# Tile 12 of a depthwise convolution: six of its 31 taps from TensorE to VectorE, and the statistics one z chunk later

**Trace summary.** The page is one execution under the profiler, slowest core; times in us unless marked ns, Lnnn a source line. Parts: engine busy times, 40 slices in busy tenths (PEclk is TensorE's granted clock), DMA queues, the critical chain, the costliest instruction groups (busy, mean ns, idle before and its releaser), DMA issues.

```text
span 884.3 us, 11806 instructions
## 1 busy us (share of the span) xinstructions
PE 857.7 (97%) x4059; PEld 712.7 (81%) x4059; DVE 606.3 (69%) x1077; ACT 399.4 (45%) x694; POOL 487.1 (55%) x272
## 2 busy tenths in 40 slices
PE   6999999999999999999899999999999999999996
PEld 5788888888888788788788788788888888877885
DVE  2899999999999859123723290158977878778207
ACT  3545444445653567420432443245655555555110
POOL 3577988886996562683744357133432433126432
PEclk9999999999999999999899999999999999999998
DMA  6232333330024322542143324322123230224312
GB/s 212 72 111 64 101 93 94 92 93 25 1 81 133 96 96 96 188 145 72 49 119 107 96 72 130 84 72 74 28 78 83 71 83 12 72 96 137 102 47 96
DMA packets 111399, 78.99 MB, mean 89 GB/s; under 512 B 14071, under 2 KB 98141, under 8 KB 111325
## 3 DMA queue, kind: packets, MB, share of 16 engines
q1 hardware_dynamic: 111356, 78.44, 29.9%
HBM read 71.87 MB, written 2.10 MB: 84 GB/s over the span
## 4 chain that ended last, share of the span: by engine, by line
PE 92%; DVE 2%; DMA 2%; SPq 1%; issue 1%; ACT 1%; POOL 0%; POOLq 0%; DVEq 0%; ACTq 0%
PE bank L1430 88%; PE bank L1695 1%; DMA pos_int<-in_positions_dram 1%; PE bank L1684 1%; PE bank L1685 1%; SPq L421 1%; DVE pt_lo L1369 0%; DVE res L1253 0%; DVE prob L1339 0%; DMA qr_stack<-qr_lo 0%; SPq L414 0%; ACT prob L990 0%; PE bank L1568 0%; PE bank L1622 0%; PE bank L1509 0%
## 5 line engine op out<-in xcount | busy, mean ns | idle before, releaser
L568 POOL TENSOR_TENSOR w_lo<-w_raw,w_hi 128x1024 fp32r<-128x1024 f32 x103 | 254.2, 2477 | 192.6 <-ACT w_hi L727 166.8
L1113 DVE SCALAR_TENSOR_TENSOR bank<-u,conv_w,bank 128x512 f32<-128x512 f32 x348 | 233.4, 746 | 0.9
L727 ACT ACTIVATE w_hi<-w_raw 128x1024 fp32r<-128x1024 f32 x103 | 107.0, 1054 | 119.1 <-PE bank L1430 62.0
L1430 PE MATMUL bank<-xt_hi,w_lo 128*128 128x512 f32 x384 | 154.0, 401 | 1.4 <-DVE xt_lo L1052 1.4
L1430 PE MATMUL bank<-xt_hi,w_hi 128*128 128x512 f32 x384 | 152.6, 397 | 0.0
L1430 PE MATMUL bank<-xt_lo,w_hi 128*128 128x512 f32 x384 | 152.5, 397 | 0.0
L1430 PEld LDWEIGHTS bank<-xt_hi,w_lo 128*128 128x128 f32 x384 | 73.1, 190 | 19.3 <-DVE xt_lo L1052 1.8
L1430 PEld LDWEIGHTS bank<-xt_lo,w_hi 128*128 128x128 f32 x384 | 73.2, 191 | 17.5 <-issue 0.5
L1430 PEld LDWEIGHTS bank<-xt_hi,w_hi 128*128 128x128 f32 x384 | 73.0, 190 | 17.1
L595 POOL TENSOR_TENSOR acc<-acc,tap_product 128x512 f32<-128x512 f32 x60 | 77.8, 1296 | 8.5 <-ACT tap_product L761 1.6
L677 POOL TENSOR_TENSOR bundle_lo<-bundle_raw,bundle_hi 128x1024 fp32r<-128x1024 f32 (+1 forms) x16 | 47.1, 2960 | 62.9 <-ACT bundle_hi L925 62.9
(11 more groups left out here) (198 smaller groups left out, 1854.8 us busy)
## 6 DMA issues: line engine op xcount, KB each, us to landing
w_raw<-in_a_w_in_dram SPq DMA_DIRECT2D x48, 512.0 KB, 3.7
w_raw<-in_b_w_in_dram SPq DMA_DIRECT2D x20, 512.0 KB, 3.6
w_raw<-in_a_w_out_dram SPq DMA_DIRECT2D x16, 512.0 KB, 3.9
w_raw<-in_b_w_out_dram SPq DMA_DIRECT2D x16, 512.0 KB, 3.6
bundle_raw<-in_b_w_uq_dram SPq DMA_DIRECT2D x16, 256.0 KB, 3.8
x_in<-in_x_dram SPq DMA_DIRECT2D x4, 512.0 KB, 6.5
res<-in_x_dram SPq DMA_DIRECT2D x4, 512.0 KB, 5.4
bundle_raw<-in_kv_w_uk_dram SPq DMA_DIRECT2D x8, 256.0 KB, 2.9
```

The costliest lines, as they stand in the source:

```text
L568: nc.gpsimd.tensor_tensor(w_lo[slot][:], w_raw[raw][:], w_hi[slot][:].bitcast(F32), ALU.subtract).then_inc(w_lo_ready, 1)
L727: nc.scalar.activation(w_hi[slot][:], w_raw[raw][:], ACT.Copy).then_inc(w_hi_ready, 1)
L1113: nc.vector.scalar_tensor_tensor(out=bank[CONV_BANK[slot]][:] if k < TAPS - 1 else acc[:, t, :], in0=u[:, t, k:k + SEQ], scalar=conv_w[:, ...
L1430: last = nc.tensor.matmul(out_ap, a, b, start=(start and n == 0 and m == 0), stop=(stop and n == len(parts) - 1 and m == 2))
```

**Starting point.**

- time, median of 3: 887.05 us (885.94 to 887.35)
- the profiled execution: 886.41 us, span 884.3 us
- TensorE busy: 857.7 us, 97%
- VectorE busy: 606.3 us, 69%
- ScalarE busy: 399.4 us, 45%
- GpSimd busy: 487.1 us, 55%
- chain that ended last: TensorE 92%

**Computes.**

```python
def conformer_conv_branch(h, w_in, b_in, conv_w, conv_b, norm_g, norm_b, w_out, b_out):
    proj = h @ w_in + b_in                      # (512, 1024) @ (1024, 6144)
    val, glu_gate, z = jnp.split(proj, 3, axis=-1)
    u = val * jax.nn.sigmoid(glu_gate)          # (512, 2048)
    u = lax.conv_general_dilated(               # each channel by itself, 31 taps
        u, conv_w[:, None, :], window_strides=(1,), padding=[(CONV_KERNEL - 1, 0)],
        dimension_numbers=('NWC', 'WIO', 'NWC'), feature_group_count=CONV_WIDTH) + conv_b
    u = jax.nn.silu(layer_norm(u, norm_g, norm_b))
    u = u * jax.nn.silu(z)
    return u @ w_out + b_out
```

**Patch.** Taps 25 to 30 of tile 12 leave TensorE. ScalarE adds the bias to the partial sum in its PSUM bank, and VectorE takes the tile as its last, with these six taps, on that bank. The lo part of tile 12's input gets a buffer of its own, so that u stays whole. The mean, the variance and the spread, and the squares, come one z chunk later; GpSimd computes 1/std ahead of the first lo split of the output projection's weights.

```diff
@@ -190,6 +190,7 @@
         val = [at(f"val{i}", reg_x, i * TILE, [P, SEQ]) for i in range(2)]
         sig = [at(f"sig{i}", reg_x, (2 + i) * TILE, [P, SEQ]) for i in range(2)]
         cu_hi = [at(f"cu_hi{i}", reg_x, 4 * TILE + 544 * i, [P, SEQ + PAD], F32R) for i in range(2)]
+        cu_lo0 = at("cu_lo0", reg_x, 4 * TILE + 1088, [P, SEQ + PAD], F32R)
         sq = [at(f"sq{i}", reg_x, place * TILE, [P, SEQ]) for i, place in enumerate((0, 1, 4, 5))]
         rstd_diag = at("rstd_diag", reg_x, 2 * TILE, [P, SEQ])
         xt_hi = at("xt_hi", reg_xt, 0, [P, KD, SEQ], F32R)
@@ -343,6 +344,11 @@
         MATRIX_TILES = (12, 13)
         MATRIX_BANK = (6, 3)
         TAP_GROUPS = tuple(range(8 * g, min(8 * g + 8, TAPS)) for g in range(4))
+        MATRIX_TAPS = (25, TAPS)
+
+        def group_taps(m, g):
+
+            return range(TAP_GROUPS[g][0], min(TAP_GROUPS[g][-1] + 1, MATRIX_TAPS[m]))
         SHARED_TILES = (3, 9)
         VECTOR_TILES = tuple(t for t in range(CT) if t not in MATRIX_TILES and t not in SHARED_TILES)
         shared_taps = [(t, k) for t in SHARED_TILES for k in range(TAPS)]
@@ -353,8 +359,8 @@
             return sum(1 for _, k in shared_taps[:n] if k > 0)
 
         SHARES_BEGIN = SHARED_TILES[0] + 2
-        MEAN_AT, VAR_AT, SPREAD_AT = 10, 13, 14
-        SQUARES = {13: range(0, 8), 14: range(8, CT)}
+        MEAN_AT, VAR_AT, SPREAD_AT = 11, 14, 15
+        SQUARES = {14: range(0, 8), 15: range(8, CT)}
         GATE_BANK = (4, 5, 6)
         RSTD_BANK = 7
         VSUM_BANK = 6
@@ -598,7 +604,7 @@
             def conv_matrices(m, g):
 
 
-                lo, hi = TAP_GROUPS[g][0], TAP_GROUPS[g][-1] + 1
+                lo, hi = group_taps(m, g)[0], group_taps(m, g)[-1] + 1
                 n = hi - lo
                 if m == 0:
                     pool.wait_ge(taps_hi_ready, 1)
@@ -612,7 +618,8 @@
 
             def conv_input_lo(m):
                 pool.wait_ge(cu_hi_ready, m + 1)
-                nc.gpsimd.tensor_tensor(u_lo[:, MATRIX_TILES[m], :], u[:, MATRIX_TILES[m], :],
+                lo = cu_lo0[:] if MATRIX_TAPS[m] < TAPS else u_lo[:, MATRIX_TILES[m], :]
+                nc.gpsimd.tensor_tensor(lo, u[:, MATRIX_TILES[m], :],
                                         cu_hi[m][:].bitcast(F32), ALU.subtract).then_inc(cu_lo_ready, 1)
 
             for t in range(CT):
@@ -638,10 +645,9 @@
                 for n in z_taps(i):
                     add_product(n)
                 add_odd_squares(SQUARES.get(i, ()))
-            split_lo(OUT0, OUT0 % 2, OUT0 % SLOTS)
-
             pool.wait_ge(var_ready, 1)
             nc.gpsimd.tensor_tensor(rstd_cols[:], var_cols[:], minus_half[:], ALU.pow).then_inc(rstd_cols_ready, 1)
+            split_lo(OUT0, OUT0 % 2, OUT0 % SLOTS)
 
             def rstd_of_row(n, r):
 
@@ -765,7 +771,7 @@
 
                 if m == 1:
                     act.wait_ge(diag_used, g + 1)
-                for k in TAP_GROUPS[g]:
+                for k in group_taps(m, g):
                     column = MATRIX_TILES[m] * TAPS + k
                     nc.scalar.activation(
                         diag_lo[:, k, :], ident[:], ACT.Copy, scale=conv_w_lo[:, column:column + 1].bitcast(F32)
@@ -778,7 +784,8 @@
             def keep_conv(m):
                 t = MATRIX_TILES[m]
                 act.wait_ge(*((diag_used, len(TAP_GROUPS)), (pe_conv_done, 1))[m])
-                nc.scalar.activation(acc[:, t, :], bank[MATRIX_BANK[m]][:], ACT.Identity,
+                out = bank[MATRIX_BANK[m]][:] if MATRIX_TAPS[m] < TAPS else acc[:, t, :]
+                nc.scalar.activation(out, bank[MATRIX_BANK[m]][:], ACT.Identity,
                                      bias=vec[:, V_CONVB + t:V_CONVB + t + 1]).then_inc(pe_conv_kept, 1)
 
 
@@ -1087,7 +1094,7 @@
 
             CONV_BANK, SUM_BANK = (4, 5), 7
             SECOND_BEGINS = 14
-            OTHERS_AT = TAPS * len(VECTOR_TILES) - 12
+            OTHERS_AT = TAPS * len(VECTOR_TILES) + TAPS - MATRIX_TAPS[0] - 12
 
             def add_to_csum(t, n):
 
@@ -1098,37 +1105,42 @@
                     nc.vector.tensor_tensor(bank[SUM_BANK][:] if n < CT - 1 else csum[:], bank[SUM_BANK][:],
                                             acc[:, t, :], ALU.add).then_inc(csum_done, 1)
 
-            def one_tap(t, k, slot, before):
+            def one_tap(t, k, inner, before):
 
                 column = t * TAPS + k
                 if k == 0:
                     dve.wait_ge(u_ready, t + 1)
                     if t >= 5:
                         dve.wait_ge(rope_ready, 2)
-                    nc.vector.tensor_scalar(bank[CONV_BANK[slot]][:], u[:, t, 0:SEQ], conv_w[:, column:column + 1],
+                    nc.vector.tensor_scalar(inner[:], u[:, t, 0:SEQ], conv_w[:, column:column + 1],
                                             vec[:, V_CONVB + t:V_CONVB + t + 1], ALU.mult, ALU.add
                                             ).then_inc(tap_done, 1)
                 else:
-                    dve.wait_ge(tap_done, before)
+                    if k == MATRIX_TAPS[0] and t == MATRIX_TILES[0]:
+                        dve.wait_ge(pe_conv_kept, 1)
+                    else:
+                        dve.wait_ge(tap_done, before)
                     nc.vector.scalar_tensor_tensor(
-                        out=bank[CONV_BANK[slot]][:] if k < TAPS - 1 else acc[:, t, :], in0=u[:, t, k:k + SEQ],
-                        scalar=conv_w[:, column:column + 1], in1=bank[CONV_BANK[slot]][:],
+                        out=inner[:] if k < TAPS - 1 else acc[:, t, :], in0=u[:, t, k:k + SEQ],
+                        scalar=conv_w[:, column:column + 1], in1=inner[:],
                         op0=ALU.mult, op1=ALU.add).then_inc(tap_done, 1)
 
             def convolve():
 
 
-                coming = list(VECTOR_TILES)
+                coming = list(VECTOR_TILES) + [MATRIX_TILES[0]]
                 running, taken, last_of = [None, None], [0, 0], [0, 0]
                 whole, done, summed, slot, others = [], 0, 0, 0, True
                 while coming or running != [None, None]:
                     if running[slot] is None and coming and (slot == 0 or done >= SECOND_BEGINS):
-                        running[slot], taken[slot] = coming.pop(0), 0
+                        running[slot] = coming.pop(0)
+                        taken[slot] = MATRIX_TAPS[0] if running[slot] == MATRIX_TILES[0] else 0
                     if running[slot] is not None:
                         t = running[slot]
                         if taken[slot] == 0 and last_of[slot]:
                             dve.wait_ge(tap_done, last_of[slot])
-                        one_tap(t, taken[slot], slot, last_of[slot])
+                        inner = bank[MATRIX_BANK[0] if t == MATRIX_TILES[0] else CONV_BANK[slot]]
+                        one_tap(t, taken[slot], inner, last_of[slot])
                         taken[slot] += 1
                         done += 1
                         last_of[slot] = done
@@ -1145,7 +1157,7 @@
                         others = False
                         dve.wait_ge(pe_conv_kept, len(MATRIX_TILES))
                         dve.wait_ge(product_added, added_before(len(shared_taps)))
-                        for t in MATRIX_TILES + SHARED_TILES:
+                        for t in MATRIX_TILES[1:] + SHARED_TILES:
                             add_to_csum(t, summed)
                             summed += 1
                 dve.wait_ge(tap_done, done)
@@ -1472,11 +1484,13 @@
 
                 pe.wait_ge(cu_lo_ready, m + 1)
                 wait(pe, evacuated, 2 * CT if m == 1 else 0)
-                for g, taps in enumerate(TAP_GROUPS):
+                for g in range(len(TAP_GROUPS)):
+                    taps = group_taps(m, g)
                     pe.wait_ge(diag_hi_ready, len(TAP_GROUPS) * m + g + 1)
-                    pe.wait_ge(diag_lo_ready, TAPS * m + taps[-1] + 1)
+                    pe.wait_ge(diag_lo_ready, sum(MATRIX_TAPS[:m]) + taps[-1] + 1)
                     parts = [(diag_hi[:, k, :], diag_lo[:, k, :], cu_hi[m][:, k:k + SEQ],
-                              u_lo[:, MATRIX_TILES[m], k:k + SEQ]) for k in taps]
+                              cu_lo0[:, k:k + SEQ] if MATRIX_TAPS[m] < TAPS else u_lo[:, MATRIX_TILES[m], k:k + SEQ])
+                             for k in taps]
                     last = product(bank[MATRIX_BANK[m]][:], parts, g == 0, g == len(TAP_GROUPS) - 1)
                     if m == 0:
                         last.then_inc(diag_used, 1)
```

**Predicted.** The prediction took TensorE, running matmuls back to back, as the bound: 887.05 - 0.9 (gain left by GpSimd) + 2.9 (wait for bank 3) = 889.1 us, with 886.8 to 891.3 us in 8 cases of 10.

**Effect.** Slower: a run takes 0.66% more time than it did.

The changed kernel took 891.46 us (median of 5, 890.1 to 892.32), the kernel before 885.94 us (883.9 to 887.35): ratio 1.0066, 95% interval 1.0050 to 1.0082, so 5.5 us slower by the medians and 5.8 us by the ratio. The profiled execution has a span of 889.7 us (884.3 before).

A forecast was written before the change was run, and what follows sets the result against it.

The forecast's parts named there:

- TensorE gives up 4.2 us of matmuls and keeps only 0.9 us, because GpSimd is not ready.: Tile 12's convolution loses 6 x 3 matmuls; waiting on GpSimd for tile 13's matrices and z chunk 1 leaves 0.9 us gain.
- VectorE's six extra taps are covered by the mean coming a chunk later.: Before the mean: six taps add 3 to 4.5 us on VectorE, the mean comes 5.6 us later, so TensorE does not wait.
- With one z chunk instead of two between the spread and the output projection, bank 3 is emptied late and TensorE waits 2.9 us.: Output projection's fourth row tile: needs bank 3 at 332.5, ScalarE empties it near 335.4, so TensorE waits 2.9 us.
- Nothing behind makes this up, as TensorE bounds the rest too.: After the bank 3 wait: TensorE sets the remaining time, so the 2.9 us lost there stays lost.
- The sum.: Whole kernel: 887.05 us, less 0.9 us gained before z chunk 1, plus 2.9 us waiting for bank 3, gives 889.1 us.

**Why the prediction was wrong.**

The prediction was 889.1 us, 2.0 us slower than the 887.05 us then known for the kernel before; measured were 891.46 us against 885.94 us, so the change cost 5.5 us. The direction held, the size did not.

- *TensorE gives up 4.2 us of matmuls and keeps only 0.9 us, because GpSimd is not ready.* Right. TensorE waited 1.33 us for tile 13's last matrices (1.5 forecast) and reached z chunk 1 at 247.93 us instead of 248.78, 0.85 us won.
- *VectorE's six extra taps are covered by the mean coming a chunk later.* Right in what it concludes: its last sum ended at 299.2 us, 2.1 us later than before (3 to 4.5 forecast), and the mean was taken only near 304.
- *With one z chunk instead of two between the spread and the output projection, bank 3 is emptied late and TensorE waits 2.9 us.* The wait came, 2.85 us long, but it did not set the end. With that bank emptied earlier and nothing else changed, the ratio to the kernel before was 1.0079 against 1.0066 with the wait: nothing was won, and the next gap of TensorE, ahead of the fifth weight tile of the output projection, grew from 2.61 to 5.70 us.
- *Nothing behind makes this up, as TensorE bounds the rest too.* This is the step that failed. In the kernel before TensorE stood for 1.55 us ahead of that fifth weight tile, put down to issue, and the prediction passed over it. It was a wait: ScalarE rounds that tile behind the sixteenth branch tile (from 356.50 us on), GpSimd needs 2.4 us for its lo part, and w_lo ended near 360.0 us, just before TensorE went on at 360.09. With the tile rounded three branch tiles earlier in the kernel before, the gap went and the ratio was 0.9973 (0.9961 to 0.9985). So the branch on VectorE and ScalarE (sixteen tiles, 1.92 us a tile on VectorE) set when TensorE could take this tile already before the change. All the slack that it had for a later spread was the 1.54 us for which ScalarE waited inside it for a z chunk.
- *The sum.* It added two of TensorE's waits, where the later spread had to be followed through the branch: 5.1 us later at its start (a chunk of 5.6 us less the 0.85 us won, and 0.3 us left open), 1.4 us given back since ScalarE no longer waits 1.54 us inside it, so 3.7 us later at the fifth tile (363.75 against 360.09).
- *No term for the clock.* Behind the 2.61 us gap the matmuls stood 0.43 us apart until 366.9, with a granted clock of 0.76 over 364 to 370 us: for about half of these 6 us the lower of its two levels, 1.2 GHz; from 341 us to the gap it had been 1.00, that is 2.4 GHz. That cost 1.4 us and makes up the 5.1 us by which the next layer starts later in the profiled execution. Whether the clock fell in the unprofiled ones isn't shown.

The main cause of the slowdown is the statistics coming one z chunk later. That half of the change alone, with all 31 taps of tile 12 on TensorE, took 890.86 us against 886.3 (ratio 1.0055), most of the loss: it makes the branch, and with it the fifth weight tile, come later, 4.3 us later in that trace. With both waits removed from the changed kernel (bank 3 emptied and the fifth weight tile rounded earlier) it was level with the kernel before: 885.39 against 885.7 us, ratio 0.9996. The kernel before with its own wait for the fifth tile removed stood at 0.9973, so about 2 us of the changed kernel's time do not come from these waits.

The Trainium skill (TensorE: Matmul & The Clock Gate, "Architectural detail: the array is 16× 32×32, not 1× 128×128") calls ScalarE's queue strictly first in, first out. The trace agrees: the rounding of the fifth tile started at 360.18 us, right behind the last branch tile, though with the same work placed earlier in the program it ran at 353.51 us without waiting for its data.

Open is a smaller part, 1 to 3 us. The six taps alone took 887.63 against 885.7 us (ratio 1.0025, 1.0013 to 1.0038), while in its profiled execution the part from the convolution to the next layer was 0.8 us shorter than before and the part behind it the same. A wait for the mean, for which VectorE's last sum was late enough in the changed kernel's trace but not in this one, could be some of it (0.9 us, an estimate); no trace shows it. The profiled executions differ by up to 4.1 us in when the convolution begins, and no run here shows whether that hangs on the kernel or on chance.

**What to carry to other kernels.**

A short gap that the profile puts down to "issue" is to be read like a wait: see which operand of the next matmul was finished last, on every engine, before calling the engine the bound. Before a start is moved later, follow it to the next point where the engines meet, through everything that stands in one engine's program order behind it; work placed at the end of that order (here a weight tile behind sixteen branch tiles) waits for the whole sequence. Waits of one engine that stand one behind the other on the same late cause are not summed: the last one takes up what the first gives back.

**What the runs showed of the hardware.**

TensorE's clock does not fall behind every gap of a given length. After the 2.85 us wait for bank 3 the next matmuls stood 0.22 us apart in the changed kernel (340.92, 341.14) and 0.43 us apart in the changed kernel with the fifth weight tile rounded earlier (341.39, 341.82). After the gap of 2.61 us they stood 0.43 us apart in the changed kernel (364.32, 364.74) and 0.23 us in the kernel with only the statistics moved (364.67, 364.90). A fall cost about the same whatever the gap: from the first matmul behind the gap to the next layer's first the trace has 75.1 us in the changed kernel (gap of 2.61 us) and 74.9 us with bank 3 emptied earlier (gap of 5.70 us), against 73.6 us in the kernel with only the statistics moved, where the clock stayed up; that is 1.4 and 1.3 us. The Trainium skill (TensorE: Matmul & The Clock Gate, "Wait — 56ns, not 53.3ns?") gives 426.7 ns from start to start for 512 columns at the lower level; the trace agrees with 0.43 us.
